# Wide 512-column matmuls for the high weights in four tile stages and the main loop of a two-layer decoder trunk

### What does this kernel compute?

```python
    x = x + mixed @ w_out[l]                               # output tiles
    # cross attention, h = rmsnorm(x), m = rmsnorm(mem)
    q = (h @ wq).reshape(b, t, X_HEADS, X_DIM)             # cross query tiles
    k = (m @ wk).reshape(b, nm, X_HEADS, X_DIM)            # key tiles
    v = (m @ wv).reshape(b, nm, X_HEADS, X_DIM)
    ...
    x = x + o @ w_xo[l]                                    # cross output tiles
    # retrieval: for the selected experts ii with gates gg
    act = gelu(einsum('td,ted->te', hh, u_tab[ii]))        # up products
    y = einsum('te,ted->td', gg * act, v_tab[ii])          # down products
```

### What was edited?

In the output, key, cross query and cross output tiles and in the main loop's up products, the high weights of a chunk are multiplied with the high and the low data at once: one matmul with 512 columns, which fills a whole bank, high data's result in its lower half and low data's in its upper half. The low weights follow with a 256-column matmul into the lower half. The two halves are then added. The output tiles add both to `x` with two VectorE operations. For keys and queries ScalarE copies the upper half out and VectorE adds the lower half. In the main loop ScalarE copies the upper half to `low_half`, VectorE adds it in PSUM, and ScalarE's GELU of step n-1 now stands at the beginning of step n.

```diff
+                def wide_tile(g, s, n, src, pairs=None):
+
+                    wait_tile(g, s)
+                    bank_free(n)
+                    for k in range(KC):
+                        if pairs and k % 2 == 0:
+                            ev(pairs, k // 2 + 1, KC // 2)
+                        hi, lo = weights(s, k)
+                        pe.matmul(wide_out(s), hi, src[:, :, k, :], start=(k == 0), stop=False)
+                        m = pe.matmul(tile_out(s), lo, src[:, 0, k, :], start=False, stop=(k == KC - 1))
+                    m.then_inc(sem(f"slot{s}_used"), 1)
...
-                        feature_tile(G_OUT + i, s, T_OUT + i * SLOTS + s, hr, pairs=None if s else "mixed_low")
+                        wide_tile(G_OUT + i, s, T_OUT + i * SLOTS + s, h_r, pairs=None if s else "mixed_low")
...
-                    feature_tile(G_XK, s, T_XK + s, mn_r)
-                group(G_XK + 1, T_XK + 4, feature_tile, mn_r)
+                    wide_tile(G_XK, s, T_XK + s, wide_r)
+                group(G_XK + 1, T_XK + 4, wide_tile, wide_r)
                 ev("p_ready", 2 * SLOTS, 3 * SLOTS)
-                groups(G_XQ, 2, T_XQ, feature_tile, hr)
+                groups(G_XQ, 2, T_XQ, wide_tile, h_r)
...
-                        feature_tile(G_XO + i, s, T_XO + i * SLOTS + s, xo_r, pairs=None if s else "xo_low")
+                        wide_tile(G_XO + i, s, T_XO + i * SLOTS + s, wide_r, pairs=None if s else "xo_low")
...
+                def up_wide(g, s, b, parity):
+
+                    wait_tile(g, s)
+
+                    pe.wait_ge(sem("up_free"), l * NK + b + 1)
+                    for k in range(KC):
+                        hi, lo = weights(s, k)
+                        pe.matmul(wide_out(parity), hi, h_r[:, :, k, :], start=(k == 0), stop=False)
+                        m = pe.matmul(tile_out(parity), lo, hr[0][:, k, :], start=False, stop=(k == KC - 1))
                     m.then_inc(sem(f"slot{s}_used"), 1)
...
-                        up(G_MAIN + i, 2 * r, AHEAD + i * 2 + r, r)
+                        up_wide(G_MAIN + i, 2 * r, AHEAD + i * 2 + r, r)
...
+                def evac_low(g, s, dst):
+
+                    used(act, l * GROUPS + g, s)
+                    act.activation(dst, wide_out(s)[:, 1:2, :], ACT.Copy).then_inc(sem("low_out"), 1)
                     high_part(l * GROUPS + g + 1, s)
...
+                def up_low(i, r):
+
+                    used(act, l * GROUPS + G_MAIN + i, 2 * r)
+                    act.activation(low_half[:, r, :], wide_out(r)[:, 1, :], ACT.Copy).then_inc(sem("up_low"), 1)
+                    high_part(l * GROUPS + G_MAIN + i + 1, 2 * r)
+
+                def gelu_whole(n, r):
+
+                    act.wait_ge(sem("up_whole"), l * (NK - AHEAD) + n + 1)
+                    act.activation(actv[:, TURN + n, :] if isinstance(n, int) else
+                                   actv[:, bass.ds(TURN + n, 1), :].rearrange("p a t -> p (a t)"),
+                                   tile_out(r), ACT.Gelu).then_inc(sem("up_free"), 1)
+
+                def main(i, first):
+                    for r in range(2):
+                        if not (first and r == 0):
+                            gelu_whole(i * 2 + r - 1, 1 - r)
+                        gated_high(i * 2 + r + 1, 1 - r)
+                        up_low(i, r)
+                        split_next(G_MAIN + i, 2 * r + 1)
...
+                def add_wide(g, k):
+
+                    used(dve, l * GROUPS + g + k // SLOTS, k % SLOTS)
+                    o = x[:, k, :]
+                    link(dve.tensor_tensor(o, o, wide_out(k)[:, 1], ALU.add))
+                    dve.tensor_tensor(o, o, tile_out(k), ALU.add).then_inc(sem("bank_free"), 1)
...
+                def add_low(n, dst):
+
+                    ev("low_out", n + 1, 2 * KC)
+                    k = n % KC
+                    dve.tensor_tensor(dst[:, k, :], tile_out(k), dst[:, k, :], ALU.add).then_inc(sem("bank_free"), 1)
...
+                def add_up(n, r):
+
+                    dve.wait_ge(sem("up_low"), l * (NK - AHEAD) + n + 1)
+                    dve.tensor_tensor(tile_out(r), tile_out(r), low_half[:, r, :], ALU.add).then_inc(sem("up_whole"), 1)
+
+                def main(i, first, last):
                     for r in range(16):
                         n, g = i * 16 + r, G_MAIN + i * 8 + r // 2
 
                         used(dve, l * GROUPS + g - 1 + r % 2, 3 - 2 * (r % 2))
...
+                        if not (first and r == 0):
+                            add_up(n - 1, (r - 1) % 2)
                         multiply(n + 1, 0 if last and r == 15 else TURN + n + 1, (r + 1) // 8 % 2, (r + 1) % 8)
                         low_part(g + r % 2, 2 - 2 * (r % 2))
```

More of the change, by code:

```diff
@@ L257, in build @@
         product = part(24576, T)
+        low_half = part(24832, 2, T)
         lbp = part(P, DEPTH, HEADS)
@@ L264, in build @@
         xo_r = mn_r
+        wide_r = part(0, 2, KC, T, of=o_r)
         u_r = [part(0, KC, T, of=o_r), part(2048, KC, T, of=o_r)]
@@ L287, in tile_out, with wide_out @@
             return bank[:, 4 + n % 2, 0:T]
+        def wide_out(n):
+            return bank[:, 4 + n % 2, :].rearrange("p (u t) -> p u t", u=2)
         def table_out(parity):
@@ L904, in evac @@
                                    ).then_inc(sem("bank_free"), 1)
+                    high_part(l * GROUPS + g + 1, s)
+                def evac_low(g, s, dst):
+                    used(act, l * GROUPS + g, s)
+                    act.activation(dst, wide_out(s)[:, 1:2, :], ACT.Copy).then_inc(sem("low_out"), 1)
                     high_part(l * GROUPS + g + 1, s)
@@ L1079, in _ @@
                     square_of(k, T_OUT)
-                evac(G_XK, 0, by_feature(kT)(0))
-                evac(G_XK, 1, by_feature(kT)(1))
+                evac_low(G_XK, 0, by_feature(kT)(0))
+                evac_low(G_XK, 1, by_feature(kT)(1))
                 take_root(l * 3 + 1)
-                evac(G_XK, 2, by_feature(kT)(2))
+                evac_low(G_XK, 2, by_feature(kT)(2))
                 for b in range(SLOTS):
@@ L1089, in _ @@
                     if b == 0:
-                        evac(G_XK, 3, by_feature(kT)(3))
+                        evac_low(G_XK, 3, by_feature(kT)(3))
                     if b == 2:
-                        evac(G_XK + 1, 0, by_feature(kT)(4))
+                        evac_low(G_XK + 1, 0, by_feature(kT)(4))
                 act.dma_start(keys, a["keys"][bass.ds(l, 1)].rearrange("a p g n -> (a p) g n")
@@ L1095, in _ @@
                 for s in range(1, SLOTS):
-                    evac(G_XK + 1, s, by_feature(kT)(SLOTS + s))
-                evac_groups(G_XQ, 2, by_feature(xq))
+                    evac_low(G_XK + 1, s, by_feature(kT)(SLOTS + s))
+                with act.Fori(0, 2) as i:
+                    for s in range(SLOTS):
+                        evac_low(G_XQ + i, s, by_feature(xq)(i * SLOTS + s))
                 ev("x_max")
@@ L1199, in gated_high @@
                                    ).then_inc(sem("gated_high"), 1)
-                gated_high(0, 0)
[L1202 to L1206, removed]
+                def up_low(i, r):
[14 more added lines that the diff above has]
+                        split_next(G_MAIN + i, 2 * r + 1)
+                gated_high(0, 0)
+                main(0, True)
+                with act.Fori(1, N_MAIN) as i:
+                    main(i, False)
+                gelu_whole(NK - AHEAD - 1, 1)
                 def tail(i, last):
@@ L1589, in _ @@
                             low_of(mn_r[1][:, c, :], mem[:, c, :], mn_r[0][:, c, :], "mn_high", c + 1, KC, "mn_low")
-                    used(dve, l * GROUPS + G_OUT + k // SLOTS, k % SLOTS)
-                    dve.tensor_tensor(x[:, k, :], x[:, k, :], tile_out(k), ALU.add).then_inc(sem("bank_free"), 1)
+                    add_wide(G_OUT, k)
                 out_of_banks(T_OUT + 2 * SLOTS)
+                def add_low(n, dst):
+                    ev("low_out", n + 1, 2 * KC)
+                    k = n % KC
+                    dve.tensor_tensor(dst[:, k, :], tile_out(k), dst[:, k, :], ALU.add).then_inc(sem("bank_free"), 1)
+                add_low(0, kT)
+                add_low(1, kT)
                 invert(l * 3 + 1)
+                add_low(2, kT)
                 link(dve.tensor_copy(rinv_p, rinv[:, :]))
                 scaled_pair(0, gain["xq"])
[L1597 to L1600, removed]
+                add_low(3, kT)
+                scaled_pair(1, gain["xq"])
+                pair_low(1, 0)
+                scaled_pair(2, gain["xq"])
+                pair_low(1, 1)
+                add_low(4, kT)
+                scaled_pair(3, gain["xq"])
+                pair_low(1, 2)
+                pair_low(1, 3)
+                for n in range(5, KC):
+                    add_low(n, kT)
+                for n in range(KC, 2 * KC):
+                    add_low(n, xq)
                 ev("x_scored")
@@ L1622, in _ @@
                 for k in range(KC):
```

(11 more changed lines are left out.)

### Where does the old version spend its time?

How to read it: one execution, slowest core, us unless ns; L and a number is a source line. 1 busy time by engine, 2 the same in 40 slices (tenths; PEclk the granted TensorE clock), 3 DMA queues, 4 the chain that set the end, 5 groups by cost and what they waited for, 6 DMA issues and landing times.

```text
span 2512.5 us, 46307 instructions
## 1 busy us (share of the span) xinstructions
PE 2456.1 (98%) x17186; PEld 2297.6 (91%) x17186; DVE 1648.1 (66%) x3022; ACT 1311.3 (52%) x2003; POOL 1121.2 (45%) x452
## 2 busy tenths in 40 slices
PE   8999999999999999999999999999999999999998
PEld 7999999999999998888789999999999999988886
DVE  7365712799997555777764666237999975567776
ACT  5575545455555444555545655455555554445554
POOL 4865776698675000000067667666976730000000
PEclk9999999999999999999999999999999999999999
DMA  6543553455777667777644444444557776677774
GB/s 215 168 135 118 168 185 124 145 173 170 252 242 244 226 203 225 244 242 244 204 170 152 135 134 165 155 145 158 175 176 245 245 257 208 206 227 237 240 244 132
DMA packets 186555, 485.59 MB, mean 193 GB/s; under 512 B 14400, under 2 KB 80960, under 8 KB 181824
## 3 DMA queue, kind: packets, MB, share of 16 engines
q1 hardware_dynamic: 179808, 442.74, 53.5%
q10 hardware_dynamic: 6624, 41.16, 4.7%
HBM read 449.24 MB, written 34.60 MB: 193 GB/s over the span
## 4 chain that ended last, share of the span: by engine, by line
PE 85%; DVE 6%; POOL 3%; ACT 3%; DMA 1%; issue 1%; SPq 0%; DVEq 0%; ACTq 0%; POOLq 0%
PE banks L796 28%; PE banks L450 17%; PE banks L452 16%; PE banks L451 16%; POOL w_lo L393 3%; PE banks L772 2%; PE banks L605 1%; DVE arena L1573 1%; ACT w_hi L828 1%; PE banks L718 1%; PE banks L689 1%; PE banks L670 1%; DMA o_f<-gates_dram 0%; DMA gates_dram<-o_f 0%; DVE arena L1508 0%
## 5 line engine op out<-in xcount | busy, mean ns | idle before, releaser
L393 POOL TENSOR_TENSOR w_lo<-ring,w_hi 128x1024 fp32r<-128x1024 f32 x448 | 1121.0, 2513 | 923.9 <-ACT w_hi L828 923.4
L828 ACT ACTIVATE w_hi<-ring 128x1024 fp32r<-128x1024 f32 x776 | 817.2, 1056 | 417.4 <-PE banks L796 329.0
L450 PE MATMUL banks<-h_r,w_hi 128*128 128x256 f32 x3216 | 917.3, 285 | 3.1 <-DVE h_r L1343 1.8
L452 PE MATMUL banks<-h_r,w_lo 128*128 128x256 f32 x3216 | 912.7, 284 | 0.0
L451 PE MATMUL banks<-h_r,w_hi 128*128 128x256 f32 x3216 | 912.5, 284 | 0.0
L450 PEld LDWEIGHTS banks<-h_r,w_hi 128*128 128x128 f32 x3216 | 618.6, 192 | 8.5 <-issue 3.3
L451 PEld LDWEIGHTS banks<-h_r,w_hi 128*128 128x128 f32 x3216 | 618.6, 192 | 3.0 <-issue 0.5
L452 PEld LDWEIGHTS banks<-h_r,w_lo 128*128 128x128 f32 x3216 | 618.5, 192 | 0.0
L796 PE MATMUL banks<-w_hi,o_r 128*128 128x512 f32 x2048 | 559.4, 390 | 1.8 <-DVE o_r L1759 1.8
L796 PEld LDWEIGHTS banks<-w_hi,o_r 128*128 128x128 f32 x2048 | 380.6, 188 | 77.7 <-DVE o_r L1759 2.2
L1727 DVE TENSOR_TENSOR w_lo<-ring,w_hi 128x1024 fp32r<-128x1024 f32 x320 | 389.9, 1218 | 10.0 <-ACT w_hi L828 10.0
(11 more groups left out here) (264 smaller groups left out, 2642.3 us busy)
## 6 DMA issues: line engine op xcount, KB each, us to landing
ring<-in_stream SPq DMA_DIRECT2D x776, 512.0 KB, 3.3
gates_dram<-o_f ACTq DMA_DIRECT2D x32, 1024.0 KB, 5.5
o_f<-gates_dram SPq DMA_DIRECT2D x32, 1024.0 KB, 7.1
arena<-in_mem ACTq DMA_DIRECT2D x2, 1024.0 KB, 13.6
arena<-in_keys ACTq DMA_DIRECT2D x2, 1024.0 KB, 4.9
arena<-in_c_decay ACTq DMA_DIRECT2D x2, 768.0 KB, 6.2
x<-in_x SPq DMA_DIRECT2D x4, 256.0 KB, 5.9
out_dram<-arena SPq DMA_DIRECT2D x4, 256.0 KB, 2.3
```

The source lines that it names most:

```text
L393: pool.tensor_tensor(w_lo[:, s, :], ring[:, s, :], w_hi[:, s, :], ALU.subtract).then_inc(sem(f"low{s}"), 1)
L450: pe.matmul(out, lhs[0], rhs[0], start=first, stop=False)
L452: return pe.matmul(out, lhs[1], rhs[0], start=False, stop=last)
L828: act.activation(w_hi[:, s, :], ring[:, s, :], ACT.Copy).then_inc(sem(f"high{s}"), 1)
```

### How long did it take before?

| | |
|---|---|
| time, median of 3 runs | 2512.59 us (2511.68 to 2512.97) |
| the profiled execution: its own time, its span | 2514.3 us, 2512.5 us |
| granted TensorE clock, mean | 0.995 |
| TensorE busy (matmul) | 2456.1 us, 98% of the span |
| VectorE busy | 1648.1 us, 66% |
| ScalarE busy | 1311.3 us, 52% |
| GpSimd busy | 1121.2 us, 45% |
| share of the chain that ended last | TensorE 85%, VectorE 6%, GpSimd 3%, ScalarE 3% |

### What was expected?

The prediction took TensorE to bound the kernel where the change acts: 2512.6 us, less 12.8 us for merged matmuls, plus 3 us for new waits, gives 2502.8 us, with a range of 2499 to 2508 us.

### What happened to the run time?

Run time stayed within half a per cent, down by 0.23%.

The kernel took 2507.17 us (median of 12 runs, 2505.97 to 2508.61) against 2512.95 us before (12 runs, 2511.24 to 2514.21): ratio 0.9977, 95% interval 0.9968 to 0.9986, 5.8 us faster. The forecast was 2502.8 us, 9.8 us faster than the 2512.6 us known then.

A forecast was written before the change was run, and what follows sets the result against it.

The forecast's parts named there:

- TensorE bounds the places changed: Key and query tiles, main loop: TensorE busy 44.00 of 44.00 and 174.15 of 175.00 us, so savings are gained nearly whole.
- A merge saves 0.0125 us, 0.10 us a tile: Wide tiles: merging two 256-column matmuls (0.2392 us) into one of 512 (0.2267 us) saves 0.0125 us, eight times a tile.
- The same saving in all 128 tiles, 12.8 us: Four stages and main loop, 32 wide tiles each in each of two layers: 0.10 us a tile, 12.8 us in all.
- The additions cost nothing inside the main loop and the key and query tiles: There, VectorE and ScalarE have room for adding the halves, one more operation of about 0.4 us each per 5.6 us.
- The second addition shows only at a stage's end: After output and cross output tiles, where TensorE waits for the last tile: about 0.5 us each, twice per layer, 2 us.
- The microsecond set aside for new waits in the key stage: Key stage: 1 us for small new waits, as VectorE takes the additions among its normalising work.
- The rival: Outside the main loop, slowed GpSimd splitting or held banks cost 0.25 us in 64 tiles, 16 us: about 2516 us; chance unstated.
- 6.4 less 3: Four stages: their counted share of the merge saving, less 3 us for second additions (2 us) and key-stage waits (1 us).

### Why the direction was right and the gain too large

The change made the kernel 5.8 us faster (ratio 0.9977, interval 0.9968 to 0.9986) because 1024 matmuls of 256 columns were merged into others, and each matmul has a fixed cost beside its columns. It brought less than the 9.8 us forecast mainly because alternating 512 and 256 column matmuls run, in the main loop, at a slower spacing than their single prices add up to: 353.3 ns a pair instead of 346, and 35 ns more for the twelve down matmuls behind them. The traces put this at 4.7 us of missing gain.

- **TensorE bounds the places changed: right.** It was busy for 168.00 of 168.00 us in a window of the new main loop and 41.00 of 41.00 us in the key and query tiles, at the full granted clock (1.00, the 2.4 GHz level) before and after.
- **A merge saves 0.0125 us, 0.10 us a tile: right where the stream is quick.** Key and query tiles went from 2.880 to 2.773 us, 0.107 us or 13.3 ns a merge; fourteen of the sixteen of a layer run so and gained 1.48 us.
- **The same saving in all 128 tiles, 12.8 us: the step that failed.** It priced each matmul from a stream of its own kind (0.2267 us for 512 columns, 0.1196 us for 256) and took the sum as the price of the alternation, 346 ns a pair. In the main loop a pair takes 353.3 ns, and the down part after it 2783 instead of 2748 ns. The up tile gained 0.062 us and the down part lost 0.035, so a step fell from 5.620 to 5.593 us only, by 0.027 instead of 0.10 us; both layers' main loops gained 1.7 us by the traces where 6.4 us were counted. With the eight wide matmuls of each up tile issued first and the eight narrow ones after them, nothing else changed, a step took 5.513 us, the full 0.107 us less than before, and the kernel 2504.12 us. With the added copies and additions taken out of the main loop but the alternation kept, a step stayed at 5.593 us, so the added work of the other engines is not the cause. With one extra float32 matmul ahead of each up tile the pairs came down to 347 ns in 62 of 64 tiles: how TensorE enters the tile decides. What in the entry does it, the kind of matmul ahead, the pause of 0.2 us that it makes or the exact moment, and why there are two spacings at all, no run shows.
- **The additions cost nothing inside the main loop and the key and query tiles: right.** With the main loop's additions the step was the same to the nanosecond as without them.
- **The second addition shows only at a stage's end, 0.5 us after the output and 0.5 us after the cross output tiles: right once.** After the output tiles TensorE's wait grew from 0.5 to 1.0 us. After the cross output tiles no wait grew. And it showed once inside the output stage, where the forecast had no wait: the sixth output tile waited about 0.1 us for a bank that a second addition held, and from there to the second key tile the spacing was the slow one (2.83 us a tile instead of 2.77). So the eight output and first two key tiles gained 0.11 us of about 1.0: some 0.5 us went into the longer wait, 0.1 into the held bank, 0.3 into the slow spacing. The cross output tiles gained 0.63 us. The microsecond set aside for new waits in the key stage was not needed.
- **The rival,** GpSimd's splitting or held banks costing 0.25 us in each of 64 tiles, did not happen; a bank was held in one output tile of each layer, for about 0.1 us. With the main loop as before, the four stages alone gave 2508.37 us, 4.8 us under the kernel before.
- **The total** came nearer than its parts. By the traces the four stages gained 4.4 us net, where the sum has 6.4 less 3; that surplus of 1.0 us hides a part of the main loop's miss, and it was not foreseen.

The Trainium skill, in "TensorE: Matmul & The Clock Gate", section "Back-to-back issue gap", says that in a real stream the spacing is set by the weight load and the matmul together. Each matmul here brings its own weights (16162 loads for 16162 matmuls), but no run here separates the part of the load in the spacing. The same section gives about 131 ns for a sustained matmul of 512 columns; here, with fp32r operands, it is 226.7 ns (263.88 us for 1164), and the measurement decides.

### What carries over to other kernels?

Where TensorE is saturated, merging two narrow matmuls that share their weights saves a fixed cost and no columns: 13.3 ns a merge here, so count the instructions beside the columns. Don't price a mixed stream from two pure ones: look at the starts in the trace, and try the order that keeps equal widths together, which gave 0.080 us a step here (5.593 to 5.513 us) by nothing but the order. Adding two halves on idle engines was free in the main loop. In the output stage, with two banks in turn, it lengthened the wait for the last tile by 0.5 us and once held a bank for 0.1 us, so look at both places.

### What was not expected of the hardware?

The same alternation of fp32r matmuls, each with its weight load, keeps one of two steady spacings: about 231 and 116 ns (347 ns a pair), or the repeating 241, 120, 236, 113, 232, 118 ns (353.3 ns a pair). In the main loop, after twelve 512-column matmuls, it fell into the slow one; with a float32 matmul in front it fell into the quick one in 62 of 64 up tiles, and into the slow one in the first up tile of each layer. Either lasted to the end of the up tile. A short wait can turn it as well: a stream of output tiles at the quick spacing came out of a wait of about 0.1 us at the slow one and kept it for the next three tiles. The matmuls behind the alternation are touched as well: twelve of 512 columns took 2783 ns after the slow spacing, 2768 ns after the quick one that the extra float32 matmul brought, and 2748 ns after narrow ones.
